# FFN 1: first operand of the first pair multiplied before its norm, its banks scaled afterwards

**Profile.** One profiled execution on the slowest core, in us unless ns is written; L12 is line 12 of the kernel. 1 busy time (PEld: TensorE's weight loads), 2 busy tenths in 40 slices (PEclk: granted clock), 3 DMA queues, 4 the chain that ended last, 5 costly groups with the idle time before them and its releaser, 6 DMA issues.

```text
span 1683.5 us, 25083 instructions
## 1 busy us (share of the span) xinstructions
PE 1673.8 (99%) x8399; PEld 1373.1 (82%) x8399; DVE 1112.9 (66%) x1574; ACT 726.7 (43%) x1378; POOL 562.5 (33%) x471
## 2 busy tenths in 40 slices
PE   9999999999999999999999999999999999999999
PEld 7888888888888889888766787888888888888887
DVE  7965555555488688458888935985555555569664
ACT  6433333333344465333378723443333333334442
POOL 0544445554130134012267422355444444310000
PEclk9999999999999999999999999999999999999999
DMA  7342222233774432220100223133333222584434
GB/s 215 81 144 94 100 100 93 99 107 114 258 265 145 162 95 88 63 81 20 38 2 2 64 75 137 39 106 107 120 112 110 93 93 106 188 283 148 144 100 163
DMA packets 101790, 191.73 MB, mean 114 GB/s; under 512 B 11539, under 2 KB 14068, under 8 KB 101708
## 3 DMA queue, kind: packets, MB, share of 16 engines
q1 hardware_dynamic: 100624, 188.50, 32.7%
q0 software_dynamic: 848, 2.10, 1.0%
q10 hardware_dynamic: 236, 0.06, 0.0%
HBM read 139.76 MB, written 50.86 MB: 113 GB/s over the span
## 4 chain that ended last, share of the span: by engine, by line
PE 97%; ACT 1%; DVE 1%; DMA 1%; issue 0%; SPq 0%; ACTq 0%; DVEq 0%
PE ps L57 30%; PE ps L59 30%; PE ps L58 30%; PE ps L1856 1%; PE ps L1763 1%; PE ps L1893 1%; PE ps L1841 1%; PE ps L1753 1%; DMA xT<-in_x 1%; ACT Pg L1969 0%; DVE A_T L2088 0%; PE ps L1908 0%; PE ps L1809 0%; PE ps L1879 0%; ACT glu L2004 0%
## 5 line engine op out<-in xcount | busy, mean ns | idle before, releaser
L521 DVE TENSOR_TENSOR ring<-w_raw,ring 128x512 fp32r<-128x512 f32 x240 | 238.0, 1007 | 219.8 <-ACT ring L516 219.5
L57 PE MATMUL ps<-hiT,ring 128*128 128x512 f32 x672 | 261.5, 389 | 0.4 <-issue 0.4
L59 PE MATMUL ps<-hiT,ring 128*128 128x512 f32 x672 | 261.4, 389 | 0.0
L58 PE MATMUL ps<-loT,ring 128*128 128x512 f32 x640 | 249.0, 389 | 0.0
L57 PE MATMUL ps<-down_ring 128*128 128x512 f32 x616 | 239.6, 389 | 0.0
L58 PE MATMUL ps<-down_ring 128*128 128x512 f32 x616 | 239.6, 389 | 0.0
L59 PE MATMUL ps<-down_ring 128*128 128x512 f32 x616 | 239.6, 389 | 0.0
L57 PE MATMUL ps<-hiB,ring 128*128 128x512 f32 x576 | 224.8, 390 | 0.3 <-DVE loB L386 0.3
L59 PE MATMUL ps<-hiB,ring 128*128 128x512 f32 x576 | 224.1, 389 | 0.0
L516 ACT ACTIVATE ring<-w_raw 128x512 fp32r<-128x512 f32 x240 | 150.5, 628 | 169.8 <-PE ps L59 162.1
L895 ACT ACTIVATE down_ring<-down_raw 128x512 fp32r<-128x512 f32 x176 | 108.6, 629 | 223.2 <-DMA down_raw<-act_dram 180.1
(11 more groups left out here) (298 smaller groups left out, 3014.6 us busy)
## 6 DMA issues: line engine op xcount, KB each, us to landing
down_raw<-act_dram SPq DMA_DIRECT2D x154, 256.0 KB, 2.6
w_raw<-in_w_gate SPq DMA_DIRECT2D x88, 256.0 KB, 3.1
w_raw<-in_w_up SPq DMA_DIRECT2D x88, 256.0 KB, 3.2
act_dram<-actT SPq DMA_DIRECT2D x88, 256.0 KB, 2.0
act_dram<-act SPq DMA_DIRECT2D x66, 256.0 KB, 2.0
wd<-in_w_down SPq DMA_DIRECT2D x44, 256.0 KB, 4.8
wd_mirrored<-in_w_down SPq DMA_DIRECT2D x33, 256.0 KB, 4.4
p_raw<-in_w_proj SPq DMA_DIRECT2D x15, 512.0 KB, 3.6
```

What stands on the lines that cost most here:

```text
L57: nc.tensor.matmul(out, w_hi, x_hi, start=first, stop=False, skip_group_check=resumed)
L58: nc.tensor.matmul(out, w_hi, x_lo, start=False, stop=False, skip_group_check=resumed)
L59: return nc.tensor.matmul(out, w_lo, x_hi, start=False, stop=last, skip_group_check=resumed)
L521: nc.vector.tensor_tensor(ring[:, e % RING, 1, :], op_source(e), ring[:, e % RING, 0, :].bitcast(F32), ALU.subtract).then_inc(op_ready, 1)
```

**Timings so far.**

| what | value |
|---|---|
| profiled execution, time | 1685.31 us |
| its span | 1683.5 us |
| PE (TensorE) busy | 1673.8 us, 99% of the span |
| DVE (VectorE) busy | 1112.9 us, 66% |
| ACT (ScalarE) busy | 726.7 us, 43% |
| POOL (GpSimd) busy | 562.5 us, 33% |
| DVE busy, first three of 40 slices, tenths | 7, 9, 6 |
| granted TensorE clock, all 40 slices | 9 tenths or more |
| chain that ended last | PE 97%, ACT 1%, DVE 1%, DMA 1% |

**Computes.**

```python
def rmsnorm(x, g):
    x32 = x.astype(jnp.float32)
    y = x32 * lax.rsqrt(jnp.mean(x32 * x32, axis=-1, keepdims=True) + EPS)
    return (y * g.astype(jnp.float32)).astype(x.dtype)
def swiglu(x, w_gate, w_up, w_down):
    return (jax.nn.silu(x @ w_gate) * (x @ w_up)) @ w_down
...
        x = x + 0.5 * swiglu(rmsnorm(x, ffn1_norm[l]), ffn1_w_gate[l], ffn1_w_up[l], ffn1_w_down[l])
        h = rmsnorm(x, mix_norm[l])
        ...
        x = x + 0.5 * swiglu(rmsnorm(x, ffn2_norm[l]), ffn2_w_gate[l], ffn2_w_up[l], ffn2_w_down[l])
```

**Modification.** B11 is split from x times gain alone, without the norm, tile by tile as x lands. The products of units 0 to 3 with it go to their banks unnormed, and VectorE multiplies each of the four banks by the norm (`first_scale`) before the B21 products are added to them. The normed B11 that the later pairs need is made behind B22, as a ninth operand `B11n`. The token sums for the norm lie between products: half 0 behind units 0 and 1, its spread in unit 2, half 1 behind the second tile of B21, its spread behind units 4 and 5. GpSimd makes two of the squares of half 1, and starts its weight sums only when B22 is split. In the first later pair the splits of T2 and T3 and two additions get other places, and the loads of x and of the weights another order.

```diff
+        def first_hi(act, m):
+            x_piece(act, 0, m)
+            nc.scalar.activation(part_hi_of(0, "B11", m), part(xT, m, 0), ACT.Copy,
+                                 scale=gains[:, 0, m:m + 1]).then_inc(part_hi, 1)
+        def first_lo(dve, m):
+            dve.wait_ge(part_hi, part_count(0, "B11", m))
+            nc.vector.scalar_tensor_tensor(out=part_lo_of(0, "B11", m), in0=part(xT, m, 0), scalar=gains[:, 0, m:m + 1],
+                                           in1=part_hi_of(0, "B11", m).bitcast(F32), op0=ALU.mult, op1=ALU.subtract
+                                           ).then_inc(part_ready, 1)
+        def first_scale(dve, u):
+            bank = ps[:, pair_bank(0, u // 2, u % 2), :]
+            dve.wait_ge(prod_done, u + 1)
+            nc.vector.tensor_tensor(bank, bank, rstd[:, 0:HALF], ALU.mult).then_inc(first_scaled, 1)
...
# TensorE, the head
                 if f == 0 and r == "B11":
-                    pe.wait_ge(op_ready, b.head_op + 2)
                     for k in range(KK):
                         pe.wait_ge(part_ready, part_count(f, r, k))
...
                         for u in units[:2]:
+                            pe.wait_ge(op_ready, b.head_op + u + 1)
...
-                    pe.wait_ge(x_squared, 2 * KT)
-                    for m in range(3, KT):
-                        mm = tok_sum(1, m, False, m == KT - 1)
-                    mm.then_inc(norm_summed, 1)
+                    tok_sums(pe, 0)
+                    units = units[2:]
+                if f == 0 and r == "B21":
+                    for k in range(KK):
+                        pe.wait_ge(part_ready, part_count(f, r, k))
+                        kc = slice(k * P, (k + 1) * P)
+                        for u in units[:2]:
+                            pe.wait_ge(op_ready, b.head_op + u + 1)
+                            pe.wait_ge(first_scaled, u - 4 + 1)
...
+                        if k == 1:
+                            tok_sums(pe, 1)
+                    rstd_rows(pe, 1)
                     units = units[2:]
...
+                    if f == 0 and r == "B21":
+                        pe.wait_ge(first_scaled, u - 4 + 1)
...
+                        if f == 0 and r == "B11" and u == 2 and k == 2:
+                            rstd_rows(pe, 0)
                     mm.then_inc(prod_done, 1)
-                    if f == 0 and r == "B11" and u == 2:
-                        rstd_rows(pe, 1)
...
+        def tok_sums(pe, h):
+            if h:
+                pe.wait_ge(x_squared, KT + KT - POOL_SQUARED)
+                pe.wait_ge(pool_product, POOL_SQUARED)
+            for m in range(KT):
+                if h == 0:
+                    pe.wait_ge(x_squared, m + 1)
+                mm = tok_sum(h, m, m == 0, m == KT - 1)
+            mm.then_inc(norm_summed, 1)
...
# VectorE, behind the lo of B22 (lo: remainders; sums: differences; ops: weight splits of the first later pair)
             lo("B22")
+            if f == 0:
+                ops(0)
+                for j in range(KK):
+                    prep_norm(dve, f, 0, j)
+                ops(1)
             sums(sum_t1)
+            if f == 0:
+                lo("B11n")
             head_gated(dve, f, 0, 0, G11, act11)
             head_gated(dve, f, 0, 1, G21, act21)
             sums(sum_t3)
             lo("T1")
-            ops(0, 1)
-            sums(sum_t2)
-            ops(2, 3)
-            lo("T2")
-            ops(*range(4, 4 + 1 + EARLY))
-            lo("T3")
+            if f == 0:
+                ops(2, 3, 4)
+                sums(sum_t2)
+                ops(5)
+            else:
+                ops(0, 1)
...
# VectorE, steps s of the first later pair (add_y empties the banks of P2, of which P5 then uses)
-            def evict(i, s):
+            def evict(i, s, head=False):
                 n = b.pair + i
-                if s == 4:
+                if s == (0 if head else 4):
                     add_y(i, 0, 3, G11, 1)
-                if s == 5:
+                if head and s == 1:
+                    for j in range(KK):
+                        split_lo(dve, f, "T2", j)
+                if s == (1 if head else 5):
                     add_y(i, 1, 4, U11, 2)
+                if head and s == 4:
+                    for j in range(KK):
+                        split_lo(dve, f, "T3", j)
...
-                    if not first or s >= EARLY:
+                    if not first or s >= (1 if head else EARLY):
                         op(i, s, last)
...
# ScalarE, behind the hi of B12 and B22
+            if f == 0:
+                ops(0)
+                hi("B11n")
+                ops(1)
             head_silu(act, f, 0, 0, G11)
             head_silu(act, f, 0, 1, G21)
             hi("T1")
...
+                ops(2, 3, 4, 5)
# ScalarE, first later pair: T2 and T3 at step 1, the copies at steps 0 and 1
...
+                    if head and s == 1:
+                        for r in ("T2", "T3"):
+                            for j in range(KK):
+                                split_hi(act, f, r, j)
...
# GpSimd
+            for m in POOL_SQUARES:
+                x_piece(pool, 1, m)
+                nc.gpsimd.tensor_tensor(squares[1][:, m, :], part(xT, m, 1), part(xT, m, 1), ALU.mult
+                                        ).then_inc(pool_product, 1)
...
+            pool.wait_ge(part_ready, part_count(0, "B22", KK - 1))
             ffn_pool(pool, 0)
...
# the loads
-            x_sync(sp, 0)
+            x_sync(sp, 0, (0,))
             for x in range(2):
                 load_w(sp, 0, x, "11", 0)
...
+            x_sync(sp, 0, (1, 2, 3))
...
# ScalarE, the start
-            for m in range(KT):
+            act.wait_ge(gains_landed, 16)
+            first_hi(act, 0)
+            ops(0, 0, 1)
+            first_hi(act, 1)
+            square(0, 0)
+            for m in range(2, KK):
+                first_hi(act, m)
+            for m in range(1, KT):
                 square(m, 0)
...
# VectorE, the start
-                    for m in range(KK):
-                        prep_scale(dve, f, m)
+                    first_lo(dve, 0)
+                    ops(0, 1)
+                    for m in range(1, KK):
+                        first_lo(dve, m)
+                    ops(2, 3)
                     tok_recip(dve, 0)
...
+                    ops(4, 5)
+                    for j in range(0, KK, 2):
+                        prep_norm(dve, f, 0, KK + j)
+                        prep_norm(dve, f, 0, KK + j + 1)
+                        for i in (j, j + 1):
+                            if j == 0:
+                                first_scale(dve, i)
+                            split_lo(dve, f, "B21", i)
+                    first_scale(dve, 2)
+                    first_scale(dve, 3)
+                    ops(6, 7)
+                    tok_recip(dve, 1)
```

More of the change, by code:

```diff
@@ L46 @@
 HEAD_PARTS = ("B11", "B21", "B12", "B22", "T1", "T2", "T3", "T4")
+SPLIT_ORDER = (HEAD_PARTS[:4] + ("B11n",) + HEAD_PARTS[4:], HEAD_PARTS)
+POOL_SQUARES = range(2)
+IDENT_PIECE = 3
+POOL_SQUARED = 2
 UNITS = [(q, x) for q in ("11", "21", "12", "22") for x in range(2)]
@@ L123, in build @@
             his[f]["B12"], los[f]["B12"] = his[f][("T4", "T2")[f]], his[f]["T3"]
+        his[0]["B11n"], los[0]["B11n"] = his[0]["B11"], los[0]["B11"]
         raws[1]["T1"] = place(112 * KB, ("rawT1_first", [P, KK, HALF], F32))[0]
@@ L174, in build @@
         BANK_X, BANK_Y, BANK_BIAS, BANK_WARM, BANK_NORM = (0, 2), (1, 3), 4, 5, 6
-        WARM = 10
+        WARM = 12
         DOWN_X, DOWN_Y = 4, 0
@@ L222, in build @@
         masks_landed, span_built, spans_stored = sem("masks_landed"), sem("span_built"), sem("spans_stored")
-        x_squared, x_scaled, x_normed = [sem(n) for n in "x_squared x_scaled x_normed".split()]
+        x_squared, first_scaled, x_normed = [sem(n) for n in "x_squared first_scaled x_normed".split()]
         rstd_step = sem("rstd_step")
@@ L260, in __init__ @@
                 self.pair = f * PAIRS
-                self.part = f * len(HEAD_PARTS) * KK
+                self.part = f * len(SPLIT_ORDER[0]) * KK
                 later = PAIRS - 1
@@ L297, in part_count @@
         def part_count(f, r, j):
-            return Base(f).part + HEAD_PARTS.index(r) * KK + j + 1
+            return Base(f).part + SPLIT_ORDER[f].index(r) * KK + j + 1
         def scaled_x(f, m, h):
@@ L302, in scaled_x, with x_piece @@
             return part_raw(f, r, m % KK)
+        def x_piece(eng, h, m):
+            piece = 4 * h + m // 2
+            eng.wait_ge(x_landed[piece], 32 if piece == IDENT_PIECE else 16)
         def x_in_place(dve, f, h, m):
             if f == 0:
-                dve.wait_ge(x_landed[4 * h + m // 2], 16)
+                x_piece(dve, h, m)
             else:
@@ L310, in x_in_place @@
                 dve.wait_ge(gla_lo_ready, 4)
[L312 to L315, removed]
         def x_normed_count(f, h, m):
-            return f * 2 * KT + h * KT + m + 1
+            if f:
```

(155 more changed lines are left out.)

**Estimate beforehand.** The prediction took TensorE, 99% busy, to bound the kernel: 4.7 us gained at the front less 2.4 us of new waits on VectorE gives 2.3 us, so 1682.5 us, range 1680.0 to 1684.6 us.

**Effect.** New time over old: 1.0023, so close to no change.

The changed kernel takes 1689.36 us, the median of 13 executions (1688.47 to 1689.95), against 1685.37 us before in the same series (1684.78 to 1686.28): a ratio of 1.0023, 95% interval 1.0015 to 1.0031. It is about 4 us slower, where 1682.5 us was forecast.

A forecast was written before the change was run, and what follows sets the result against it.

The forecast's parts named there:

- the front: Start of the kernel: the unscaled first operand skips the norm's wait, so the first product comes near 6.9 us, 8.6 us earlier.
- the net lead: TensorE after the start: token sums and a second spread between products add about 3.7 us, leaving 4.9, taken as 4.7 us.
- what comes back: First later pair: VectorE late for the second product's weights and first addition; new TensorE waits 1.0 to 3.5 us, likely 2.4.
- the additional VectorE work: Between the fourth operand and the first later pair: four normings and four remainders more on VectorE, about 5.3 us.
- The way to the other side: GpSimd, starting earlier, slows eight additional VectorE operations by about 1.1 us each: waits some 9 us, 1689 us; slower 0.09.

**Why the prediction was wrong.**

**The cause of the outcome.** TensorE reaches the first pair of weight blocks that is multiplied by sums (the first later pair) 4.06 us earlier (57.39 against 61.45 us), but there it lives on VectorE's operands, and VectorE's work for them begins no earlier (30.98 against 30.55 us) and is longer by 7.36 us (3.77 us of norming and 3.59 us of remainders). So the lead becomes waits, and they outgrow it. With these eight operations alone cut to 8 columns the kernel took 1686.82 us, 1.0011 of the time before: the additional work is 2.5 us of the loss and not all of it. With the differences for T3, T2 and T4 cut as well, everything else as changed, it took 1681.92 us, 0.9983 of the time before; these differences are in the old kernel too, but it had only one wait of 0.43 us there to lose with them. With eight such operations added to the kernel before and nothing of the new front, it took 1691.82 us, 1.0038 of it. GpSimd's sums run beside this work; no run took them away.

**Right: what bounds the kernel, and where.** The prediction said that TensorE sets the time and that VectorE, nearly solid from 41 us on, would be late for the second product's weights and for the first addition. The first of these waits is there, 1.17 us. The first addition came in time; TensorE waited 1.04 us for the second one, which stands behind the remainders of T2 in the new order.

**Nearly right: the front.** The prediction put the first product at 6.9 us and the net lead at 4.7 us; measured were 7.47 us and 4.06 us.

**Wrong: the size of what comes back.** The prediction took 1.0 to 3.5 us of new waits, 2.4 us as likely, off the lead. Measured in the profiled executions: four waits of 1.17, 1.04, 1.99 and 1.18 us, less the 0.43 us that the old kernel had, is 4.95 us; the low clock behind the third costs about 1.6 us; counted from start to start of products each wait is 0.16 us longer than the trace gives it, and each restart costs about 0.1 us. The last product of the kernel begins 3.46 us later than before (1683.37 against 1679.91 us); with the lead of 4.06 us, 7.5 us came back. These add up to 7.3 us of it. Three things were missing from the sum:

- It looked at VectorE's deadlines up to the first addition only. The longest wait, ahead of the first product with T3, comes from the differences for T4, one of the operands made by sums, which VectorE makes 4.3 us later than before: ScalarE waited 5.46 us for them, in order, ahead of the copy that empties TensorE's bank. The trace names VectorE's weight split as what ended the wait; but that was long done, and the copy ends 0.10 us before the product, in the changed kernel as with the eight operations cut.
- It took the additional VectorE work at 5.3 us, its time alone. Beside GpSimd's sums it was 7.36 us.
- It counted no clock. Behind the wait of 1.99 us the granted clock was 0.52 for about 3.5 us. Yet this was no independent loss: with the wait filled and the clock held at 1.00, the kernel took 1690.31 us, no less than without, since the next waits grew.

The wait at 114 us, in the second later pair, lies behind all that the prediction considered, and by the traces it sets the end: the addition that TensorE waits for there begins 3.44 us later than in the old kernel (113.58 against 110.14 us), and the last product of the kernel 3.46 us later. In the old kernel that addition ended only 0.29 us ahead of the product that needs it (110.82 and 111.11 us), so a lead of 4 us could pay only if it came earlier too. With the third wait filled, the product behind this addition began at 114.47 us, against 114.31 us without. By the trace its delay follows from the same lateness: VectorE makes the last activations of the first pair behind the differences for T4, so GpSimd's sums of them begin at 82.03 us instead of 77.71 us; their stores stand ahead of the loads of the next weights in one queue, and these are loaded at 89.24 us instead of 84.98 us; GpSimd's sums of the weights begin 3.5 us later, and VectorE's splits beside those (5.17 us for three, as before the change) hold up the addition. With 20 of VectorE's operations cut, a wait of 1.85 us stayed there; no run took this chain out alone.

**The way to the other side.** The prediction gave 1689 us, with waits of some 9 us, if GpSimd slowed all eight additional operations by 1.1 us each. The time came out so, but by luck and not that way: GpSimd cost these eight 2.1 us in all (3.77 and 3.59 us against 2.73 and 2.50 us for four of each kind alone).

**The new order** of T2, T3 and the additions is not at fault: with the old order put back the changed kernel took 1693.58 us, and with the eight additional operations cut as well 1689.93 us, where the new order took 1686.82 us.

**What to carry to other kernels.**

An earlier start of the bounding engine is worth only as much as the engines that feed it come earlier too: compare the start of the feeder's chain in that stage (here 30.98 against 30.55 us) before counting the lead. Work that the change moves behind the start goes to the engine with the least slack there, and its price is the time beside its neighbours, not the time alone. Follow every deadline of the feeder to the end of the stage and into the next one, also through a third engine or a queue that takes its work in order, and see how much room the old kernel had at each (here 0.29 us in the second later pair).

**What the runs showed of the hardware.**

VectorE and GpSimd hold each other up, and either can win. Four VectorE differences took 2.48 us with no sum of GpSimd beside them (those for T4) and 6.88 us beside GpSimd's sums (those for T2, with the eight additional operations cut); in the changed kernel the differences for T2 took 2.49 us, and two sums of GpSimd beside them and the operations that follow 6.93 us. Elsewhere two sums took 3.0 to 3.5 us in most places, and 7.78 and 9.00 us where VectorE ran nearly without a pause. The Trainium skill, "SBUF — State Buffer", section "SBUF: two separate sides", says that the two share a port pair as an exclusive lock, that a VectorE operation with two inputs in SBUF contends for it with a GpSimd operation that reads SBUF, and that whichever starts first has it for the whole instruction. The traces agree that each holds the other up, but do not show that one instruction waits for one other: with the eight operations cut, VectorE's four differences for T3 at full speed (2.48 us from 51.85 us) and the four remainders behind them passed while two sums of GpSimd took 7.78 us (from 52.55 us).

The granted clock fell behind a wait of 1.99 us (to 0.52), not behind one of 1.17 us; in one execution it was 0.50 behind waits of 0.54 and 0.92 us ahead of the first product. What of that decides was not tried. Nor was an earlier norm of the second half, which would start VectorE's chain earlier.
